# Standing-weight products with the high and low activations as one 512-column operand, and h normalised ahead of its split

**Trace summary.** How to read it: one execution, slowest core, us unless ns; L and a number is a source line. 1 busy time by engine, 2 the same in 40 slices (tenths; PEclk the granted TensorE clock), 3 DMA queues, 4 the chain that set the end, 5 groups by cost and what they waited for, 6 DMA issues and landing times.

```text
span 470.4 us, 8292 instructions
## 1 busy us (share of the span) xinstructions
PE 464.2 (99%) x3244; PEld 434.9 (92%) x3244; DVE 325.0 (69%) x439; ACT 235.8 (50%) x279; POOL 12.7 (3%) x24
## 2 busy tenths in 40 slices
PE   7999999999999999999999999999999999999997
PEld 7788888999999999999999889999999999999995
DVE  2895574767566579765567577987777777776773
ACT  3975564554555343344344337574544545555530
POOL 1100040000000000000000020000000000000000
PEclk9999999999999999999999999999999999999999
DMA  8979454343435445545564244365454545454102
GB/s 246 395 268 346 184 180 178 125 145 106 163 100 210 167 155 183 187 180 222 198 233 181 89 180 159 118 244 196 178 178 178 178 184 184 176 200 193 45 0 89
DMA packets 13843, 83.75 MB, mean 178 GB/s; under 512 B 1536, under 2 KB 1664, under 8 KB 4352
## 3 DMA queue, kind: packets, MB, share of 16 engines
q1 hardware_dynamic: 13824, 83.48, 48.8%
HBM read 82.42 MB, written 1.05 MB: 177 GB/s over the span
## 4 chain that ended last, share of the span: by engine, by line
PE 94%; ACT 2%; DVE 2%; DMA 1%; SPq 1%; issue 0%; POOL 0%; ACTq 0%
PE bank L784 30%; PE bank L786 30%; PE bank L785 30%; DMA raw<-stream 1%; PE bank L874 1%; PE bank L901 1%; PE bank L883 1%; ACT w_hi L292 1%; DVE qkv L777 1%; PE bank L893 1%; DVE w_lo L497 1%; PE bank L885 0%; ACT qkv L314 0%; ACT acts L302 0%; PE bank L946 0%; PE bank L902 0%
## 5 line engine op out<-in xcount | busy, mean ns | idle before, releaser
L784 PE MATMUL bank<-acts,w_hi 128*128 128x256 f32 (+1 forms) x800 | 228.1, 285 | 0.0
L786 PE MATMUL bank<-acts,w_lo 128*128 128x256 f32 (+1 forms) x800 | 226.3, 283 | 0.0
L785 PE MATMUL bank<-acts,w_hi 128*128 128x256 f32 (+1 forms) x800 | 226.3, 283 | 0.0
L489 DVE TENSOR_TENSOR w_lo<-raw,w_hi 128x2048 fp32r<-128x2048 f32 x74 | 169.4, 2291 | 58.8 <-ACT w_hi L279 58.5
L279 ACT ACTIVATE w_hi<-raw 128x2048 fp32r<-128x2048 f32 x74 | 141.5, 1917 | 110.3 <-PE bank L786 107.0
L784 PEld LDWEIGHTS bank<-acts,w_hi 128*128 128x128 f32 x800 | 153.4, 192 | 0.6 <-DVE acts L688 0.2
L785 PEld LDWEIGHTS bank<-acts,w_hi 128*128 128x128 f32 x800 | 153.4, 192 | 0.4
L786 PEld LDWEIGHTS bank<-acts,w_lo 128*128 128x128 f32 x800 | 153.3, 192 | 0.0
L784 PE MATMUL bank<-w_hi,acts 128*128 128x512 f32 x216 | 85.0, 393 | 1.8 <-DVE acts L520 1.4
L785 PE MATMUL bank<-w_lo,acts 128*128 128x512 f32 x216 | 84.2, 390 | 0.0
L786 PE MATMUL bank<-w_hi,acts 128*128 128x512 f32 x216 | 84.1, 390 | 0.0
(11 more groups left out here) (100 smaller groups left out, 250.4 us busy)
## 6 DMA issues: line engine op xcount, KB each, us to landing
raw<-stream SPq DMA_DIRECT2D x74, 1024.0 KB, 4.8
raw<-stream SPq DMA_DIRECT2D x12, 256.0 KB, 7.1
x_tok<-x SPq DMA_DIRECT2D x4, 256.0 KB, 4.0
out<-qkv SPq DMA_DIRECT2D x4, 256.0 KB, 2.1
qkv<-norm_ffn SPq DMA_DIRECT2D x1, 512.0 KB, 5.5
prm<-params SPq DMA_DIRECT2D x1, 105.0 KB, 4.3
```

The costliest lines, as they stand in the source:

```text
L489: dve.tensor_tensor(w_lo[:, slot, :], raw[:, slot, :], w_hi[:, slot, :].bitcast(F32), ALU.subtract).then_inc(lo_ready, 1)
L784: pe.matmul(out_, st(0), mv(0), start=start, stop=False)
L785: pe.matmul(out_, st(0), mv(1), start=False, stop=False)
L786: return pe.matmul(out_, st(1), mv(0), start=False, stop=stop)
```

**Timings so far.**

| what | value |
|---|---|
| median of three runs | 472.31 us |
| span of the profiled execution | 470.4 us |
| TensorE (PE) busy | 464.2 us, 99%, 3244 matmuls |
| VectorE (DVE) busy | 325.0 us, 69% |
| ScalarE (ACT) busy | 235.8 us, 50% |
| granted TensorE clock | 1.000 of full speed |
| one low-part split of a weight unit, 128x2048, on VectorE (L489), 74 of them | 2.291 us |
| one high-part copy of a weight unit, 128x2048, on ScalarE (L279), 74 of them | 1.917 us |
| 128x512 add, multiply or subtract on VectorE | 0.69 us |
| 128x512 copy on ScalarE (L447) | 0.631 us |
| VectorE and ScalarE busy, 310 to 400 us | 68.46 and 46.98 of 90 us |
| TensorE busy, same stretch | 90.00 of 90 us |

**Reference program.**

```python
xn = rmsnorm(x, norm_mix)
z = xn @ w_in                      # 1024 -> 8192: bg, cg, xa, q, k, v, ga, gb
branch_a = (bg * causal_dwconv(cg * xa, conv_a_w)) @ w_out_a
branch_b = attention(rmsnorm(q), rmsnorm(k), v) @ w_out_b     # 8 heads of 128, causal
merged = sigmoid(ga) * branch_a + sigmoid(gb) * branch_b
h = x + merged @ w_o
u = causal_dwconv(rmsnorm(h, norm_ffn) @ w_up, ffn_conv_w) + ffn_conv_b   # 1024 -> 5632
gate, val = u[..., :D_FF], u[..., D_FF:]
out = h + (silu(gate) * val) @ w_down                         # 2816 -> 1024
```

**Patch.**

- `feature_tile` issues two matmuls for each k in place of three: the high weights against high and low activations side by side (512 columns: high x high in the first half of a bank, high x low in the second), and the low weights against the high activations (256 columns), added to the second half. A unit's two tiles now take two banks, and units alternate between two bank pairs, where they took turns over four banks.
- Eviction is in two steps: ScalarE copies the cross half of both tiles (`copy_cross`), and VectorE adds the main half (`join_cross`). What was one VectorE operation with a gate or a conv result becomes an add and a multiply.
- In the FFN, GpSimd joins the split h again and multiplies it by `r_row`, ScalarE and VectorE split the result into acts region 2, and w_up units from the fifth on read it and need no scaling. The first four read the h that is not normalised and are scaled in a pass of their own.
- The order of TensorE's work at the FFN start changes a little, and the last hidden pair moves to other tiles of acts.

The sections C, B, OUTB and the attention loop are changed as the ones shown.

```diff
@@ -122,13 +122,29 @@
...
-
-        banks = [ctx.enter_context(nc.psum_tensor(f"bank{i}", [P, 512], F32)) for i in range(8)]
+        hn_feat = qflat[:, 0:2048].rearrange("p (k t) -> p k t", k=KT)
+
+        bank_pairs = [ctx.enter_context(nc.psum_tensor(f"bank{i}", [P, 2, 512], F32)) for i in range(4)]
+        banks = [bank_pairs[i // 2][:, i % 2, :] for i in range(8)]
...
-        r_ps = {"x": banks[3], "h": banks[7]}
-        upb = banks[4:6]
+        r_ps = {"x": banks[3], "h": banks[0]}
+        def feature_banks(n):
+
+            return bank_pairs[n % 2]
+
+        def high_part(pair):
+
+            return pair[:, :, 0:SEQ]
+
+        def cross_part(pair):
+
+            return pair[:, :, SEQ:2 * SEQ]
+
+        up_pairs = bank_pairs[2:4]
...
@@ -267,6 +281,13 @@
                 pool.tensor_scalar(sst[:, t:t + 1], rh[:, t:t + 1], 1.0 / D, EPS, ALU.mult, ALU.add).then_inc(h_rms_step, 1)
                 pool.wait_ge(h_rms_step, 2 * t + 2)
                 pool.tensor_tensor(rh[:, t:t + 1], sst[:, t:t + 1], half[:, 0:1], ALU.pow).then_inc(h_rms, 1)
+            pool.wait_ge(hT_ready, 2 * TT)
+            pool.tensor_tensor(hn_feat, acts[:, 1, 0, :, :].bitcast(F32), acts[:, 1, 1, :, :].bitcast(F32),
+                               ALU.add).then_inc(hn_joined, 1)
+            pool.wait_ge(hn_joined, 1)
+            pool.wait_ge(r_row_ready, 2)
+            pool.tensor_tensor(hn_feat, hn_feat, r_row[:].rearrange("p (a t) -> p a t", a=1).to_broadcast([P, KT, SEQ]),
+                               ALU.mult).then_inc(hn_scaled, 1)
 
 
@@ -357,6 +378,11 @@
             qkv_section(SEC_V, False)
 
 
+            def copy_cross(n, into):
+
+                act.wait_ge(weights_used, n + 1)
...
-                               ACT.Copy).then_inc(gate_copied, 1)
+                copy_cross(n, gates[:, u // 4, 2 * (u % 4):2 * (u % 4) + 2, :])
 
 
...
@@ -425,12 +457,23 @@
 
 
 
+            def copy_cross_up(u, j):
+
+                first = isinstance(j, int) and j == 0
+                act.wait_ge(weights_used, U_FFN + 1 + u if first else j * 3 + (U_FFN + u))
+                if not first:
+                    act.wait_ge(up_conv, j * 4 + (2 * u - 2))
+                act.activation(up_sc[:, u, :, :], cross_part(up_pairs[u]), ACT.Copy).then_inc(up_crossed, 1)
+
             def tap2(u, j):
 
+                if isinstance(j, int) and j < 2:
+                    act.wait_ge(up_scaled, j * 2 + u + 1)
+                else:
+                    act.wait_ge(up_taken, j * 2 + (u + 1))
+                if not (isinstance(j, int) and j == 0):
+                    act.wait_ge(s_product, j * 2 + (u - 1))
                 for g in range(2):
-                    act.wait_ge(up_scaled, j * 4 + (2 * u + g + 1))
-                    if g == 0 and not (isinstance(j, int) and j == 0):
-                        act.wait_ge(s_product, j * 2 + (u - 1))
                     col = j * 4 + (2 * u + g)
                     act.activation(y_up[:, u, g, :], up_sc[:, u, g, :], ACT.Identity,
...
+            copy_cross_up(0, 0)
             split_hi(0, ffn_landed, 32, U_FFN + 1)
             tap2(0, 0)
+            copy_cross_up(1, 0)
             split_hi(1, ffn_landed, 32, U_FFN + 2)
             silu(0, 1)
             tap2(1, 0)
+            copy_cross_up(0, 1)
             split_hi(2, ffn_landed, 32, U_FFN + 3)
+            act.wait_ge(hn_scaled, 1)
+            act.activation(acts[:, 2, 0, :, :], hn_feat, ACT.Copy).then_inc(hn_hi, 1)
             silu(1, 3)
             hidden_hi(2, None)
             tap2(0, 1)
             silu(0, 5)
+            copy_cross_up(1, 1)
             tap2(1, 1)
             split_hi(3, ffn_landed, 32, U_FFN + 4)
...
 
             for u in range(2):
+                copy_cross_up(u, j)
                 tap2(u, j)
...
+
+            def join_cross(n, into):
+
+                dve.wait_ge(cross_copied, n + 1 - U_GA)
+                dve.tensor_tensor(into, high_part(feature_banks(n)), into, ALU.add).then_inc(unit_taken, 1)
 
             def attention_tail(h):
                 par = h % 2
@@ -596,6 +653,7 @@
                                   ALU.mult).then_inc(probs_ready, 1)
                 if u:
                     attention_out(u - 1)
...
@@ -613,11 +670,10 @@
                 n = U_X + u
                 split_lo((n + 3) % SLOTS, n + 4)
                 two = slice(2 * u, 2 * u + 2)
-                dve.wait_ge(weights_used, n + 1)
-                if u == 0:
-                    dve.wait_ge(feat_taken, 4)
-                dve.tensor_tensor(u_feat[:, two, :], bank_pair(zb[n % 4]), u_feat[:, two, :], ALU.mult).then_inc(feat_taken, 1)
-                dve.wait_ge(feat_taken, 5 + u)
+                join_cross(n, conv_feat[:, two, :])
+                dve.wait_ge(unit_taken, n + 1 - U_GA)
+                dve.tensor_tensor(u_feat[:, two, :], conv_feat[:, two, :], u_feat[:, two, :], ALU.mult).then_inc(feat_done, 1)
+                dve.wait_ge(feat_done, n + 1 - U_X)
                 for tap in (2, 1, 0):
...
             for u in range(4):
                 n = U_OUTA + u
                 two = slice(2 * u, 2 * u + 2)
-                dve.wait_ge(weights_used, n + 1)
-                dve.tensor_tensor(u_feat[:, two, :], bank_pair(zb[n % 4]), gates[:, 0, two, :], ALU.mult).then_inc(feat_taken, 1)
-                dve.wait_ge(feat_taken, n + 1 - U_C)
+                join_cross(n, u_feat[:, two, :])
+                dve.wait_ge(unit_taken, n + 1 - U_GA)
+                dve.tensor_tensor(u_feat[:, two, :], u_feat[:, two, :], gates[:, 0, two, :], ALU.mult).then_inc(feat_done, 1)
+                dve.wait_ge(feat_done, n + 1 - U_X)
                 dve.tensor_tensor(br_feat[:, two, :], u_feat[:, two, :], br_feat[:, two, :], ALU.add).then_inc(m_sum, 1)
...
-            def scale_up(u, j):
-                first = isinstance(j, int) and j == 0
-                dve.wait_ge(weights_used, U_FFN + 1 + u if first else j * 3 + (U_FFN + u))
-                for g in range(2):
-                    dve.tensor_tensor(up_sc[:, u, g, :], upb[u][:, g * SEQ:(g + 1) * SEQ], r_row[:],
+            def take_up(u, j):
+
+                dve.wait_ge(up_crossed, j * 2 + (u + 1))
+                dve.tensor_tensor(up_sc[:, u, :, :], high_part(up_pairs[u]), up_sc[:, u, :, :], ALU.add).then_inc(up_taken, 1)
+                if isinstance(j, int) and j < 2:
+                    dve.wait_ge(up_taken, j * 2 + u + 1)
+                    dve.tensor_tensor(up_sc[:, u, :, :], up_sc[:, u, :, :],
+                                      r_row[:].rearrange("p (a t) -> p a t", a=1).to_broadcast([P, 2, SEQ]),
                                       ALU.mult).then_inc(up_scaled, 1)
...
             hidden(0, 1)
             taps(1, 0)
             hidden(1, 2)
-            scale_up(0, 1)
+            take_up(0, 1)
+            dve.wait_ge(hn_hi, 1)
+            dve.tensor_tensor(acts[:, 2, 1, :, :], hn_feat, acts[:, 2, 0, :, :].bitcast(F32), ALU.subtract).then_inc(hn_ready, 1)
             hidden_lo(1)
             split_lo(2, U_FFN + 7)
             taps(0, 1)
...
-            def feature_tile(slot, a, bank, region, half=None):
-
+            def feature_tile(slot, a, pair, region, half=None):
+
+                high, cross = pair[:, a, 0:SEQ], pair[:, a, SEQ:2 * SEQ]
                 for k in range(KT) if half is None else range(4 * half, 4 * half + 4):
-                    last = three_pass(
-                        bank[:, a * SEQ:(a + 1) * SEQ],
-                        lambda h: weights(h, slot)[:, k * 256 + a * P:k * 256 + (a + 1) * P],
-                        lambda h: acts[:, region, h, k, :] if isinstance(region, int) else
-                        acts[:, bass.ds(region, 1), h, k, :].rearrange("p a t -> p (a t)"),
-                        k == 0, k == KT - 1)
+                    if isinstance(region, int):
+                        both, hi = acts[:, region, :, k, :], acts[:, region, 0, k, :]
+                    else:
+                        both = acts[:, bass.ds(region, 1), :, k, :].rearrange("p a h t -> p (a h) t")
+                        hi = acts[:, bass.ds(region, 1), 0, k, :].rearrange("p a t -> p (a t)")
+                    tile_cols = slice(k * 256 + a * P, k * 256 + (a + 1) * P)
+                    pe.matmul(pair[:, a, :].rearrange("p (h t) -> p h t", h=2), w_hi[:, slot, tile_cols], both,
+                              start=k == 0, stop=False)
+                    last = pe.matmul(cross, w_lo[:, slot, tile_cols], hi, start=False, stop=k == KT - 1)
                 return last
 
@@ -909,16 +977,16 @@
                 if u < HEADS:
                     turn_qk(u)
                 pe.wait_ge(lo_ready, n + 1)
-                if u < 4:
-                    pe.wait_ge(qkv_copied, 2 * (u // 2) + 2)
+                if u < 2:
+                    pe.wait_ge(qkv_copied, 2 * u + 2)
                 else:
-                    pe.wait_ge(gate_copied, u - 3)
-                feature_tile(slot, 0, zb[slot], 2)
```

(148 more changed lines are left out.)

**Effect.** Run time went up by 1.6%.

The changed kernel takes 480.64 us (median of 4, 479.38 to 481.23) and the kernel before, run beside it, 472.91 us. The ratio is 1.0158, 95% interval 1.0136 to 1.018: slower by 7.7 us where 6 us less were forecast.

The account below looks back on a forecast made before the run. The prediction took TensorE to bound the kernel, busy 464.2 of 470.4 us. Its terms, -10.7 (stream) + 0.8 (output projection) + 4.0 (first down product), summed to -5.9 us, giving 466.4 us, range 463.0 to 470.3.

Parts of the forecast that it names:

- 10.7 us gained in TensorE's stream: All 800 triples: a wide and a narrow matmul take 0.347 us, 0.013 less than three narrow ones; 10.7 us gained.
- 0.8 us lost at the output projection: Start of the output projection: the longer eviction chain adds 1.4 us to the last activation split, so TensorE waits 0.8 us.
- 4 us at the first down product: First down product: added VectorE and ScalarE work puts the split at 306.5, TensorE's arrival at 302.4; 4 us of wait.
- GpSimd's passes should be done by then: FFN start: GpSimd's two 2048-wide passes should be done by the first down product's wait; no time counted for them.
- VectorE was nearly gapless: Before the first down product: VectorE has almost no gaps, and now also gets a 2.28 us subtraction and 0.6 us scalings.
- its sentence on the other side: GpSimd slows VectorE at the FFN start, 5 us more, and units wait: about 481 us; slower by over 0.5%: 0.06.
- 50 units waiting 0.2 us each: Conv and attention stretches, in the opposing case: VectorE falls behind, so each of the 50 units waits 0.2 us.
- The steady stretches: Steady stretches: a unit lasts 5.55 us, both evicting engines keep slack with two bank pairs; no wait expected.

**Why the prediction was wrong.**

The change makes one 512-column matmul of two 256-column ones in each of 800 triples, evicts in two steps, and builds a normalised h early in the FFN. The prediction said 466.4 us, from 10.7 us gained in TensorE's stream, 0.8 us lost at the output projection and 4 us at the first down product. Measured were 480.64 us against 472.91.

**The main cause: the second split of h, and above all GpSimd's part in it.** With the second split taken out and all else of the change kept, the kernel took 467.9 us, 12.7 us less than with it. With only GpSimd's two 2048-wide passes left out it took 473.25 us, so 7.4 of the 12.7 us are GpSimd's and 5.4 us are those of the copy on ScalarE and the subtraction on VectorE. The granted clock is in both: between executions of like granted clock the first is about 5 us (479.38 against 473.99 to 474.57, all at 0.993) and the second 4.0 us (at 1.000). The split was to save VectorE a scaling for each later w_up unit, and that scaling costs nothing: with every unit scaled, TensorE had no wait in the FFN.

**The step that failed: GpSimd's passes should be done by then.** It asked only whether they end before their result is needed. They did, at 286.21 and 295.82 us, long before ScalarE took the result at 304.80. What they did meanwhile was hold up VectorE, which had hardly a gap in that stretch. Two small multiplies lasted 4.79 us in place of 0.48, and a scaling 4.39 us in place of 0.69; TensorE waited 2.9 and 2.3 us for what comes behind them, waits that are gone without GpSimd's passes, and the delay went on into the wait at the down product (4.9 us, against 3.6 us without them). That VectorE was nearly gapless was in the prediction; that GpSimd would take 8 us from it stood only in its sentence on the other side, where GpSimd's passes slow VectorE at the FFN start by 5 us. That sentence named 481 us, and that 480.64 was measured is luck: the 10 us it gave to 50 units waiting 0.2 us each never came (behind the kernel's start TensorE waited over 0.4 us at three places alone, all at the FFN start), and in their place stand 5.4 us by which the stream fell short and a dearer wait at the down product, neither of which it named.

The Trainium skill, SBUF — State Buffer, section "Who interferes with whom", states that a VectorE instruction with two SBUF inputs, or one such as `tensor_scalar` in a two-port mode, contends with a GpSimd instruction that reads SBUF, and that whoever issues first blocks the other for the whole instruction. The trace agrees: the `diag` multiplies (`tensor_scalar`) and the scaling (both inputs in SBUF) last until the pass of GpSimd ends (4.79 and 4.39 us), and the add with an input in PSUM keeps its 0.68 us. In the other direction, the pass of GpSimd that started 0.11 us behind a subtraction of VectorE lasted 6.65 us, 4.47 us of them behind that subtraction's end, where its other pass, an add, took 4.57 us.

The Trainium skill, GPSIMD Engine Reference, section "3.1 Elementwise — side-by-side cycle accounting", gives 4497 ns for a float32 `tensor_tensor` add of 2048 elements on GpSimd. The trace agrees, with 4.57 us.

**The gain of the stream was mis-sized.** The mechanism holds: without the second split, undoing the wide matmul in seven of eight triples takes 5.2 us more. But the prediction took 0.347 us for a wide matmul and a narrow one, adding 0.227 and 0.120 us that were each read in a run of equal matmuls. Alternating, the pair takes 0.353 us, so 5.3 us are gained and not 10.7. With a tile's eight wide matmuls issued first and then its eight narrow ones, the tile went from 2.83 to 2.79 us, 3.5 of the missing 5.3 us over 100 tiles, and the kernel from 467.9 to 465.4 us: the greater part of what is missing is the price of alternating. Why, no run shows.

**The wait at the down product was seen, and priced too low.** Predicted were 4.0 us. Without GpSimd's passes it was 3.6 us, but its price in time was 5.4 us. Of these 5.4 us, 4.0 stand between executions whose granted clock was 1.000 throughout; the rest comes with the clock. In the changed kernel the granted clock fell to 0.50 during the wait, and the matmuls behind it started 0.426 us apart in place of 0.227, which is another 2.2 us. The clock's own cost had no term in the sum.

The Trainium skill, TensorE: Matmul & The Clock Gate, section "What's actually happening", states that the clock is gated by recent activity and that a pause brings it down. The traces agree for the 4.9 us wait and for the one of 3.6 us without GpSimd's passes, where the clock went to 0.50; behind the waits of 2.9 and 2.3 us it stayed at 1.00.

**What held.** The wait at the output projection was about 0.3 us where 0.8 us were forecast. The steady stretches, where two bank pairs replace four banks and eviction takes two engines, showed no wait over 0.3 us, as predicted: with seven of eight wide matmuls undone, no second split and the two-step eviction kept, the kernel took 473.07 us against 472.44 before.

The account, by medians: about -4.5 us for wide matmuls with their eviction, +5.4 us for the copy and the subtraction of the normalised h, +7.4 us for GpSimd's passes. These are differences from run to run and so must add up, to 8.2 us, the distance of the changed kernel's 480.64 us from the 472.44 us of the kernel before beside the experiments; beside the changed kernel it took 472.91 us, 7.7 us less.

**What to carry to other kernels.**

An idle engine is not free: before giving GpSimd a pass over SBUF, look which VectorE operations run beside it, and count each that starts behind the pass and reads two SBUF operands, or is a `tensor_scalar` from SBUF to SBUF, as lasting until the pass ends. Ask of work that is put into a stretch where VectorE has no gaps not only when its result is needed, but what stands behind it in the queue, and allow for the clock's fall where TensorE may wait as long as here (3.6 and 4.9 us). Ask, too, whether the pass that such work saves was holding anything up; here it was not. A matmul's cost read in a run of equal ones doesn't hold for a mix; keep matmuls of one width together where the sums allow it.

**What the runs showed of the hardware.**

- The fixed part of a float32r matmul: 0.120 us for 256 columns and 0.227 us for 512, which is 0.0133 us over 256 / 2.4 GHz and 512 / 2.4 GHz each. Alternating, the pair takes 0.353 us and not 0.347.
- At a granted clock of 0.50 the 512-column matmul takes 0.426 to 0.427 us in two kernels, which is 512 / 1.2 GHz with no fixed part to be seen.
- GpSimd and VectorE block each other whole: 0.48 us became 4.79 and 0.69 became 4.39. Even an operation of GpSimd on 128x1 elements takes 2.14 us in the changed kernel when it starts 0.19 us behind a 2.29 us subtraction of VectorE; its twin, 8 us later, takes 0.19 us:

```profile
272.27 2.14 POOL L279 TENSOR_TENSOR rh<-ssh 128x1 f32<-128x1 f32 x1 [206.99 <-ACT gates L436]
...
280.56 0.19 POOL L279 TENSOR_TENSOR rh<-ssh 128x1 f32<-128x1 f32 x1 [5.23 <-ACT gates L436]
```

- The granted clock of whole executions of one kernel varied between 0.992 and 1.000 for the kernel before, with times of 474.8 to 471.4 us. In the changed kernel's trace a part of the loss lies in the first microseconds (0.88 from 0 to 12 us, 1.00 in the trace of the kernel before), where the matmuls wait for the first splits: 1.9 us at one place, and between 1.4 and 3.0 us there in all the kernels.
